# Norms spread over gate steps, and the sample's gMLP value rows taken first

## The edit

Four things change.
1. In the gate stage the tail `wait` is handed out from step 1 on (step 0 for the narrow group): two steps of it per gate step while the next one is not an `ap`; then two `ap` per gate step, or one in the narrow group; what is left goes in at step 7.
2. In the first v groups the `sq`, `nm` and `rs` stay where they were, behind the second tile; the `ap` come one behind a v group of block 0 and two behind one of block 1.
3. In the second pass v blocks 2 to 7 take the sample's group first, and its `rv` stands behind its last v group, ahead of the eight last v groups of groups 0 and 1.
4. The norm weights have eight buffers: the two of before, the three `ad` buffers and three pieces of the rstd buffer. SP loads all eight once the sample's last "gn" chunk is applied, and stores each when its product is there. ACT waits for all stores ahead of the first rstd of layer 1's MLP in the second pass.

```diff
 def ple_bundles(st, l, gi, n, wait):
@@
-        if dc == 1 or (dc == 0 and n < 512):
-            steps += wait
-            wait = []
+        if dc >= 1 or n < 512:
+            take = 2 if wait and wait[0][0] != "ap" else 1 if n < 512 else 2
+            steps += wait[:take]
+            wait = wait[take:]
         if l == 0 and dc >= 1:
             steps.append(("sq", st, "gn", gi, dc - 1))
         if l == 0 and dc >= 2:
             steps.append(("nm", st, "gn", gi, dc - 2))
+        if dc == 7:
+            steps += wait
@@ def gmlp_steps
                 out.append(("vv", st, gi, j, t))
-                if wait and i == 1:
-                    out += wait
-                    wait = []
+                while wait and wait[0][0] in ("sq", "nm", "rs") and i == 1:
+                    out.append(wait.pop(0))
+                for _ in range(1 + j if i or j else 0):
+                    out += wait[:1]
+                    wait = wait[1:]
+    order = [2, 0, 1] if ng == 3 else [0, 1]
     for j in range(2, 8):
-        for gi in range(ng):
+        for gi in order:
             out += [("vv", st, gi, j, t) for t in tiles_of(*grp[gi])]
-    out += [("rv", st, gi) for gi in range(ng)]
+            if j == 7 and gi == 2:
+                out.append(("rv", st, gi))
+    out += [("rv", st, gi) for gi in range(2)]
@@ buffers
     vgr = [carve(9 * SLB + 8192 + i * 1536, [384], F32) for i in range(2)]
+    vgr += [a[:, 0:384] for a in adr] + [rs_t[:, 384 * i:384 * i + 384] for i in range(3)]
@@ ACT, rs
+                if ph == "fn1" and st == NST - 1 and gi == 0:
+                    act.wait_ge(gst, 128)
@@ DVE, rv
                     if t == TPS:
+                        dve.wait_ge(vgl, 128)
                         for j in range(8):
-                            dve.wait_ge(vgl[j % 2], 16 * (j // 2 + 1))
-                            dve.scalar_tensor_tensor(vgr[j % 2], ..., vgr[j % 2], ...)
+                            dve.scalar_tensor_tensor(vgr[j], ..., vgr[j], ...)
@@ SP
-                for j in range(10):
-                    ...
+                for j in range(8):
+                    sp.wait_ge(vgs, j + 1)
+                    sp.dma_start(out=gvs[:, j * 384:(j + 1) * 384], in_=vgr[j]).then_inc(gst, 16)
+            elif k == "vv" and s == ("vv", NST - 1, 0, 2, 0):
+                sp.wait_ge(aps, AP["ap", st, "gn", 2, 7])
+                for j in range(8):
+                    sp.dma_start(out=vgr[j], in_=vgd[j * 384:(j + 1) * 384].partition_broadcast(128)).then_inc(vgl, 16)
```

More of the change, by code:

```diff
@@ L605, in build_program @@
     kcl = sem("cache_loaded")
-    vgl = [sem(f"vg_loaded{i}") for i in range(2)]
-    gst = [sem(f"gv_stored{i}") for i in range(2)]
+    vgl = sem("vg_loaded")
+    gst = sem("gv_stored")
     outs = sem("small_stored")
@@ L1129, in dve_program @@
                 if st == NST - 1 and l == 1 and f == 0:
-                    dve.wait_ge(gst[0], 64)
-                    dve.wait_ge(gst[1], 64)
+                    dve.wait_ge(gst, 128)
                 if f == 0 and l == 0 and st == 0:
@@ L1173, in dve_program @@
                     if t == TPS:
+                        dve.wait_ge(vgl, 128)
                         for j in range(8):
-                            dve.wait_ge(vgl[j % 2], 16 * (j // 2 + 1))
-                            dve.scalar_tensor_tensor(vgr[j % 2], gvn[j][:, t, :], rsv_t[:, t:t + 1], vgr[j % 2], ALU.mult, ALU.mult).then_inc(vgs, 1)
+                            dve.scalar_tensor_tensor(vgr[j], gvn[j][:, t, :], rsv_t[:, t:t + 1], vgr[j], ALU.mult, ALU.mult).then_inc(vgs, 1)
                         dve.wait_ge(vgs, 8)
@@ L1300, in sp_program @@
         sp.wait_ge(outs, 80)
-        for i in range(2):
-            sp.wait_ge(gst[i], 64)
+        sp.wait_ge(gst, 128)
     sp_program()
```

## What the kernel has to compute

```
n = rms_norm(h, g_mix[1])                       # ahead of the gMLP: "gn"
z = gelu(n @ w_uv);  u, v = z[:3072], z[3072:]
v = rms_norm(v, v_g)                            # an output for sample rows
s = ws @ v (per chunk of 128, 8 groups) + b_s   # "spatial" matmul
h = h + (u * s) @ w_out
h = h + relu(rms_norm(h, g_ffn) @ w1)**2 @ w2
gate = sigmoid(rms_norm(h, g_ple) @ w_gate)     # norm "pn"
h = h + gate * (p @ w_proj)
```

## Where the time went without the edit

| | |
|---|---|
| median of 3 runs | 2284.09 us |
| profiled execution | 2291.87 us |
| its span, slowest core (core 1) | 2290.8 us |
| spans of the eight cores | 2276.8 to 2290.8 us |
| PE busy | 2022.7 us, 88% |
| DVE, ACT busy | 866.0 and 768.9 us |

### One profiled run, no edit

How to read it: one execution, slowest core, us unless ns; L and a number is a source line. 1 busy time by engine, 2 the same in 40 slices (tenths; PEclk the granted TensorE clock), 3 DMA queues, 4 the chain that set the end, 5 groups by cost and what they waited for, 6 DMA issues and landing times.

```text
span 2290.8 us, 34824 instructions; the slowest of 8 cores (2276.8 to 2290.8 us)
## 1 busy us (share of the span) xinstructions
PE 2022.7 (88%) x11984; PEld 1031.4 (45%) x11984; DVE 866.0 (38%) x1751; ACT 768.9 (34%) x1603; POOL 78.5 (3%) x150
## 2 busy tenths in 40 slices
PE   0788999989999999984887799998894999999998
PEld 0354444436554444431454455443562554455444
DVE  0444331264562242153343244116543651243226
ACT  1575330163322332022575433004431322332013
POOL 0000000000000000001000000000000000000000
PEclk9999999999999999997799999999897999999999
DMA  9230433325334533357130143321443234334212
GB/s 174 86 56 13 81 74 65 65 36 100 73 66 78 92 74 74 65 130 158 34 63 1 38 74 59 62 51 28 73 74 82 46 56 78 76 60 74 49 35 84
DMA packets 39231, 157.96 MB, mean 69 GB/s; under 512 B 6280, under 2 KB 10760, under 8 KB 28552
## 3 DMA queue, kind: packets, MB, share of 16 engines
q0 software_dynamic: 22784, 129.15, 31.3%
q1 hardware_dynamic: 16280, 26.60, 3.8%
HBM read 273.86 MB, written 11.80 MB: 125 GB/s over the span
## 4 chain that ended last, share of the span: by engine, by line
PE 78%; DVE 6%; ACT 5%; DMA 4%; issue 4%; SPq 0%; ACTq 0%; DVEq 0%
PE pb L834 20%; PE pb L844 19%; PE pb L868 8%; PE pb L898 7%; PE pb L876 7%; PE pb L860 4%; DMA hT<-xT 3%; PE pb L825 3%; PE pb L725 3%; DVE nT L1069 2%; ACT sq L910 2%; PE pb L711 2%; DMA gvs<-arena 1%; PE pb L754 1%; PE pb L762 1%
## 5 line engine op out<-in xcount | busy, mean ns | idle before, releaser
L844 PE MATMUL pb<-arena,wr 128*128 128x512 bf16 (+1 forms) x2560 | 481.7, 347 | 0.0
L834 PE MATMUL pb<-nT,wr 128*128 128x512 bf16 (+1 forms) x2560 | 471.5, 347 | 0.2
L834 PEld LDWEIGHTS pb<-nT,wr 128*128 128x128 bf16 x2560 | 229.1, 98 | 241.7 <-issue 0.7
L844 PEld LDWEIGHTS pb<-arena,wr 128*128 128x128 bf16 x2560 | 228.8, 98 | 242.2 <-issue 0.2
L910 ACT ACTIVATE sq<-hT 128x512 bf16<-128x512 f32 (+1 forms) x232 | 128.1, 556 | 519.0 <-DVE hT L1146 428.8
L1135 DVE TENSOR_TENSOR arena<-ad 128x512 bf16<-128x512 f32 x320 | 190.0, 610 | 290.6 <-ACT ad L1006 290.6
L1006 ACT ACTIVATE ad<-pb 128x512 f32<-128x512 f32 x320 | 163.8, 532 | 304.0 <-PE pb L834 302.1
L876 PE MATMUL pb<-nT,wr 128*128 128x512 bf16 (+1 forms) x960 | 196.4, 352 | 9.9 <-ACT arena L1032 9.5
L711 PE MATMUL pb<-sq,ones_d 128*128 128x512 bf16 (+1 forms) x248 | 89.4, 365 | 116.8 <-ACT sq L910 116.5
L898 PE MATMUL pb<-arena,wr 128*128 128x512 bf16 (+1 forms) x960 | 185.4, 351 | 2.2 <-DVE tp L1192 2.2
L1144 DVE TENSOR_TENSOR tp<-pb,rstd 128x512 f32<-128x512 f32 (+1 forms) x80 | 48.9, 611 | 361.8 <-PE pb L844 361.6
(11 more groups left out here) (111 smaller groups left out, 1589.8 us busy)
## 6 DMA issues: line engine op xcount, KB each, us to landing
wr<-w POOLq DMA_DIRECT2D x64, 1024.0 KB, 8.8
wr<-w_v POOLq DMA_DIRECT2D x16, 768.0 KB, 8.3
wr<-w_u POOLq DMA_DIRECT2D x16, 768.0 KB, 7.3
wr<-w_x POOLq DMA_DIRECT2D x16, 768.0 KB, 7.4
hT<-xT SPq DMA_DIRECT2D x32, 256.0 KB, 25.4
wr<-w_g POOLq DMA_DIRECT2D x8, 1024.0 KB, 8.6
yT<-hT SPq DMA_DIRECT2D x32, 256.0 KB, 2.1
wr<-w_q POOLq DMA_DIRECT2D x4, 1024.0 KB, 16.1
```

Source lines behind the costliest of these rows:

```text
L834: ins = pe.matmul(out[:, 0:n], w[:, kc, f % 4 * 128:(f % 4 + 1) * 128], nT[:, kc, t0:t0 + n], start=(kc == 0), stop=(kc == 7))
L844: ins = pe.matmul(out[:, 0:n], w[:, f, :], hid[:, f, t0:t0 + n], start=(f == 0), stop=(f == 31))
```

## Expected

Idle time of PE, at work in 88% of the span, was taken as the bound. The sample part's 34 us plus 10 for the norms made 44, taken as 43: 2284.1 to 2241 us, range 2232 to 2251.

## Measured

Run time went down by 1.8%.

The changed kernel takes 2245.0 us in the median (2243.6 to 2247.0), the kernel before 2285.0 beside it: ratio 0.9822, 95% interval 0.9808 to 0.9837, so by the ratio 40.7 us less (37 to 44). The prediction was 2241 us, range 2232 to 2251. In some runs the cores of one die were disturbed and the run was over 1.5% slower; the ratios and ranges leave such runs out, the medians don't, and of e4 one run was left.

The account below looks back on a forecast made before the run.

Parts of the forecast that it names:

- both parts: Sample's v rows, second pass: 34 us gained, bounds 31 and 37; norms between gate steps: 10 us, bounds 1 and 19.
- The sample part: Second pass, v to u: 40.3 us lost before, less a 4.3 us stall and 2.2 for the clock, 34 us gained.
- Rival 2: Better than reckoned: clock stays high after shorter stalls, chain as short as in the first pass; 52 us, 2232, chance 0.13.
- The early chain and the loads: Second pass: ACT's 4.2 us pause hidden under 6.6 us of PE's banks; norm weights landed after 39 us, needed 80 later.
- rivals 3 and 4: Loads come late, sample gain shrinks to 2: 2272, chance 0.07; or loads hold the weight stream: 2298, chance 0.03.
- Gate stages: Norms between gate steps gain 1.2 + 2.5 (first pass, layer 0), 3.2 (layer 1), 4.2 + 2 (second pass).
- DVE's lag per step: Gate steps with two chunks: DVE takes 2.85 us against PE's 2.4, falling 0.45 us behind per step for four steps.
- first v stage: PE loses 3.0: First pass: group 1's chunks alternate with square sums, last chunk at 521.3 but wanted at 518.3; costs 3.0 us.
- Rival 1: Only the sample part pays; DVE pays the bursts back in full, with the v stage's new stall on top: 2250, chance 0.15.

Follow-up runs that it names:

- e4: The changed kernel with the ring of two buffers again, its new order of the v groups kept: 2271.5 us, a single run.
- e5: The changed kernel with the old order of the v groups, the sample's rv last, but eight buffers loaded ahead: ratio 0.9842, 2249.5 us.
- e3: The changed kernel with all eight applied norms of the first v groups in one burst behind the second tile again: ratio 0.9804, 2241.5 us.
- e1: The kernel before with only the norms spread over gate steps and first v groups, the sample's v rows as before: ratio 0.9955, 2273.1 us.
- e6: e3 with group 0's rv moved ahead of group 1's last four v groups, in both passes: ratio 0.9793, 2238.1 us.

## Afterwards

### Why the prediction was right, and where it missed

- **Size and sign.** 43 us forecast, 40.7 measured (37 to 44), inside the range; 4 us above the point. The prediction says that its range reaches the bounds of both parts; 31 + 1 and 37 + 19 us would give 2252 and 2228, so at the lower end it does not.
- **The sample part.** 34 us on core 1, measured 33.6 there (u to MLP) and 29.8 to 33.9 over the eight cores; the prediction had seen that other cores had less to win. Its steps held: PE resumes after 11.88 us (11.8 forecast), stall 4.36 (4.3), then 16 matmuls at the lower level again, 2.8 us for the clock in all (2.2). Rival 2 wanted a high clock there. e4 and e5 show that the cause was the ring, as argued.
- **The early chain and the loads.** Both hidden as reckoned: no v matmul waited for ACT in the second pass; the eight loads landed in under 10 us, each longer than the old median of 4.9 but all at once, so rivals 3 and 4 had no ground. The next GELU began 0.02 us after the end of a table load of 1.28 us. So the price of 2.66 us for a switch (the Trainium skill, ScalarE: Activation LUTs, What ACT_TABLE_LOAD costs) doesn't hold here. A block of weights issued at 1618.35 landed 19.4 us later, among the eight loads, and no PE wait stood there. This agrees with what the Trainium skill (DMA: Bandwidth & Descriptors, Issuing engines are not separate DMA queues) says, that transfers of different issuers interleave.
- **Gate stages.** First pass, layer 0: the forecast 1.2 + 2.5 holds a loss of some 0.7 that it puts into the v stage; for the gate stage alone it is some 4.3, measured 4.6. Layer 1: 3.2 against 1.8 to 3.7 over the cores. Second pass: 6.2 against 6.1 on core 6, and that this fits to 0.1 is in part luck: there group 1 gained 5.0 (4.2 forecast) and the sample group 2.2 (2), and group 0, at which the sum had nothing, lost 1.1 to a longer low clock; cores 0 and 4 gained 8.3 and 9.1. DVE's lag per step came out as waits of 0.2 to 0.3 us in layer 0 and 0.4 in layer 1 of the first pass. Not all others are under 1 us: one of 1.03 is left in layer 1, as the sum had it, and two of 1.90 and 1.99 in the first groups of the second pass's gate stages.
- **The step that missed is "first v stage: PE loses 3.0".** The waits at group 1 were 3.2 us, but the stage grew by 6.2. What the sum lacked are two terms: the low clock behind four waits of under 1 us each (1.3 us), and the first v group, which waits for group 0's last chunks (1.8 us). In the place of the second the prediction had about 0.7 us for the statistics matmul in the v stage, and that one waited 1.39 us before and after; what DVE's lag at the end of the gate stage delayed was the chunks. e3 got 4.2 us back by undoing this step alone.
- **Rival 1** (only the sample part pays) is refuted by e1: the norms alone gain, though only two thirds of what was forecast for them: by the stages of core 6 6.4 us in e1 and 6.8 in the changed kernel, against 10.

### What to carry to other kernels

Work that is moved off a burst pays only where someone stands behind the burst; where no one does (v banks are evicted by ACT) spreading only makes the last piece late, and its consumer waits for it. A transfer on the critical path of a ring was cured here by buffers that are idle at that time, not by doing the work earlier: the earlier place alone moved a 27 us wait, and PE then stood 31.8 us in one wait where it had stood 7.7 and 27.4. When a chain is pulled forward, count what queues behind it on its engine and pull it far enough that the queue is empty before the next chain comes.

### What the runs showed that was not expected

Four waits of 0.34, 0.82, 0.34 and 0.82 us with single matmuls between them took the granted clock to 0.79 over eight us. Five waits of 0.40 to 1.03 us with ten matmuls between them, in layer 1's gate stage of the changed kernel (1009.9 to 1021.3), left it at 1.00. In the kernel before one of 2.34 us lowered it in the second pass and the same one in the first pass did not the earlier trace rows; one of 3.09 us (e6) lowered it to 0.50 for some six us. A stall of PE can't be priced by its length alone: the low clock behind it cost 1.3 us in the v stage and 2.8 us in e6, nearly as much as the wait itself.
